# SyncE waits for TensorE's progress before it asks for the weights of the first filling

## The chip, the cores and the metric

The kernel runs on the 8 cores of one Trainium2 chip, each with its own program queue per engine and no exchange between cores. The metric is the device time of one execution in microseconds (us), that of the slowest core. The three timed runs of the kernel before took 333.6, 357.06 and 394.35 us; their median is 357.06 us. The profiled execution, on which all reading below rests, took 331.26 us.

## The reference, cut to what matters

A two-layer decoder trunk in float32 runs for a prompt of 1024 positions (plus 16 meta tokens) and for 8 samples of 4 new positions, with shared weights:

```python
# layer 0
z = rmsnorm(x) @ w_in                      # conv input, two gates, q (8x64), k (2x64), v (2x64)
ya = gate_b * conv_width3(gate_c * xa)     # short causal convolution
yb = sliding_window_attention(q, k, v)     # window 128, per-head norm of q and k, sinks
x = x + concat([ya, yb]) @ w_out
x = x + square(relu(rmsnorm(x) @ w_up[0])) @ w_down[0]
# layer 1
x = x + pool_mix(rmsnorm(x))               # trailing windows 2, 4, 8, 16, then a 256x256 map per group
x = x + square(relu(rmsnorm(x) @ w_up[1])) @ w_down[1]
```

Model width 1024, hidden width 4096. Outputs are the two results and the new states (last keys, values, conv and pooling rows).

## The kernel before, in words

Each core takes 128 prompt positions with their halo and one sample, so that it needs every weight once: 156 blocks of 8 tiles of 128 x 128 float32 (512 KB a block), laid out in memory in the order in which TensorE uses them. Two blocks are a chunk of 1024 KB. On the chip `w_raw` has room for RAW_SLOTS = 12 chunks, used in turn.

All weight requests are made by SyncE, whose queue is the function `_(sp)` printed below; it issues them one behind the other. Blocks 0 to 3 (B_FIRST = 4) come as halves (`first_half`, L315, 256 KB each), mixed with the four pieces of the input `x_cols` (L322, L326). Blocks 4 and 5 come whole (`first_block`, L311). Then come `const` (L329) and, from chunk C_FIRST = 3 on, whole chunks (L343), with the small inputs (conv state, caches, masks, sinks, pooling state) between chunks 4 and 7. None of the requests up to chunk 11 waits for anything. From chunk 12 on, a request waits until its slot is free: `block_done`, which TensorE counts up at the last product of each block, must reach 2 * (c - 11).

TensorE (`_(pe)`) works through the blocks in order. `wait_raw(b)` makes it wait for the block's first half, block or chunk, and `first_products` for the second half. Blocks 0 to 3 give key, value and half of the query for two rows of tiles at a time (`acts` is the scaled input); behind block 3 stands the mean for the first norm (L402), behind block 5 the statistics of the keys (L434, which needs `const`) and the turning of the values (L442), behind blocks 6 and 7 statistics of the queries (L451), behind blocks 8 to 15 the attention. Blocks 18 to 25 are the output projection, 26 to 89 the first MLP, 90 and 91 the pooling map, 92 to 155 the second MLP. Block b of the text is `b` of the loop over BLOCKS; chunk c holds blocks 2c and 2c + 1. Every product is one call of `product` (L384), which the trace shows as two matmuls, so a block is 16 matmul records.

GpSimd issues the small outputs from its own queue; before them it waits for the conv state and the pooling state. Thirty-six matmuls on constant data (L600) run ahead of block 0.

Of the kernel before, what the change touches and what calls it, by code (L numbers as in the profile page):

```python
# [71 lines left out]
RAW_SLOTS = 12  # L72
B_FIRST = 4
# [60 lines left out]
def trunk_program(nc, ins, outs):  # L134
    with ExitStack() as ctx:
        def sem(name):
            return ctx.enter_context(nc.semaphore(name))
# [95 lines left out]
        block_done = sem("block_done")  # L233
# [35 lines left out]
        def raw_block(b):  # L269
            return w_raw[:, (b // CB) % RAW_SLOTS, (b % CB) * BW:(b % CB + 1) * BW]  # L270
# [34 lines left out]
        @block.sync  # L305
        def _(sp):

            stream = ins["stream"]

            def first_block(b):  # L310
                sp.dma_start(raw_block(b), stream[b // CB, :, b % CB * BW:(b % CB + 1) * BW]).then_inc(first_in[b], 16)  # L311

            def first_half(i):
                b, cols = i // 2, slice(BW // 2 * (i % 2), BW // 2 * (i % 2 + 1))
                sp.dma_start(raw_block(b)[:, cols], stream[b // CB, :, b % CB * BW:(b % CB + 1) * BW][:, cols])\  # L315
                    .then_inc(half_in[i], 16)

            for i in range(4):
                first_half(2 * i)
                if i == 0:  # L320
                    sp.dma_start(prm[:, 0:G_ALL], ins["params"]).then_inc(params_in, 16)
                    sp.dma_start(xT[:, 0:2, :], ins["x_cols"][:, 0:2, :]).then_inc(x_in[0], 16)  # L322
                first_half(2 * i + 1)
                if i < 3:
                    k = slice(2 * i + 2, 2 * i + 4)
                    sp.dma_start(xT[:, k, :], ins["x_cols"][:, k, :]).then_inc(x_in[i + 1], 16)  # L326
            for b in range(B_FIRST, CB * C_FIRST):
                first_block(b)
            sp.dma_start(const[:, :], ins["const"]).then_inc(const_in, 16)  # L329
            for c in range(C_FIRST, CHUNKS):  # L330
                if c == 6:
                    sp.dma_start(masks[:, :], ins["masks"]).then_inc(masks_in, 16)
                    sp.dma_start(sinks[:, :], ins["sinks"]).then_inc(sinks_in, 16)
                if c == 5:
                    sp.dma_start(conv_old[:, :, :], ins["conv_state"]).then_inc(conv_state_in, 16)
                    sp.dma_start(k_cache[:, :], ins["k_cache"]).then_inc(caches_in, 16)
                    sp.dma_start(v_cache[:, :], ins["v_cache"]).then_inc(caches_in, 16)
                if c == 7:
                    sp.dma_start(pool_old[:, :, :], ins["pool_state"]).then_inc(pool_state_in, 16)
                if c >= RAW_SLOTS:  # L340

                    sp.wait_ge(block_done, CB * (c - RAW_SLOTS + 1))
                sp.dma_start(w_raw[:, c % RAW_SLOTS, :], stream[c]).then_inc(raw_in[c % RAW_SLOTS], 16)  # L343


            for half in range(4):
                sp.wait_ge(y_ready, 2 * half + 2)
                sp.dma_start(outs["y_cols"][:, 2 * half:2 * half + 2, :], xT[:, 2 * half:2 * half + 2, C_OWN:C_FAR])\
                    .then_inc(y_stored, 16)
            sp.wait_ge(y_stored, 64)  # L350
# [936 lines left out]
```

## Time and profile before

| What | us |
|---|---|
| profiled execution, device time | 331.26 |
| its span on the slowest core (6) | 329.4 |
| spans of the 8 cores | 326.3 to 329.4 |
| TensorE matmuls, busy on core 6 | 321.8 |
| timed runs | 333.6, 357.06, 394.35 |

A span goes from the first to the last instruction of a core. The engine rows give busy time, the timeline gives the start and the length of runs of like instructions, and the rows of DMA issues give the time from SyncE's instruction to the landing of the last byte.

### The profile page before, as it was taken

To read this page: it belongs to the slowest core of one execution; us is meant where nothing else is said; L and a number is where in the kernel's file an instruction comes from. 1 tells how busy PE (TensorE), PEld (TensorE's weight loads), DVE (VectorE), ACT (ScalarE), POOL (GpSimd) and SP (SyncE) were. 2 spreads that over 40 slices of the span, in tenths; PEclk is the share of its full clock that TensorE was granted. 3 is DMA by queue.
4 is the path that set the end of the run, shared out by engine and by line. 5 is a ranking of instruction groups with operands and counts; after the bars stand their busy time and mean duration, and the time that the engine had idled before them with its cause. 6 is when DMAs were issued, how large, how long until landed. Compare 5 with 4: busy or idle time off the path is not lost.

```text
span 329.4 us, 5920 instructions; the slowest of 8 cores (326.3 to 329.4 us)
## 1 busy us (share of the span) xinstructions
PE 321.8 (98%) x2628; PEld 314.9 (96%) x2628; DVE 70.8 (22%) x208; ACT 54.2 (16%) x157; POOL 6.1 (2%) x19
## 2 busy tenths in 40 slices
PE   8789999999999999999999999999999999999996
PEld 6679897999999999999999999999999999999995
DVE  1321696311111111100111111762122110000100
ACT  2324253012111111111111111512112110000000
POOL 1000300100000000000000000000000000000000
PEclk9999999999999999999999999999999999999999
DMA  6999999997999999999998777699999999900000
GB/s 151 275 335 320 330 270 321 341 150 138 316 323 344 326 339 341 335 350 338 332 329 305 262 268 268 226 267 289 291 297 281 298 292 280 316 7 16 2 16 18
DMA packets 15353, 84.87 MB, mean 258 GB/s; under 512 B 2288, under 2 KB 3712, under 8 KB 5728
## 3 DMA queue, kind: packets, MB, share of 16 engines
q1 hardware_dynamic: 15056, 84.10, 81.9%
q0 software_dynamic: 272, 0.39, 0.4%
q8 instruction: 21, 0.34, 0.4%
q14 instruction: 4, 0.03, 0.0%
HBM read 83.72 MB, written 0.93 MB: 257 GB/s over the span
## 4 chain that ended last, share of the span: by engine, by line
PE 93%; DMA 3%; SPq 2%; issue 0%; DVE 0%; DVEq 0%
PE acc L384 90%; DMA w_raw<-in_stream 3%; SPq L315 1%; PE acc L465 1%; PE acc L505 1%; SPq L326 1%; PE acc L491 1%; PE acc L518 0%; PE acc L451 0%; PE acc L402 0%; PE acc L483 0%; PE acc L434 0%; PE acc L498 0%; PE acc L442 0%; SPq L322 0%
## 5 line engine op out<-in xcount | busy, mean ns | idle before, releaser
L384 PE MATMUL acc<-acts,w_raw 128*128 128x147 f32 (+4 forms) x1312 | 164.9, 287 | 2.9 <-DMA w_raw<-in_stream 2.8
L384 PEld LDWEIGHTS acc<-acts,w_raw 128*128 128x128 f32 x1312 | 161.1, 190 | 6.7 <-DMA w_raw<-in_stream 3.3
L384 PE MATMUL acc<-hidden,w_raw 128*128 128x147 f32 (+1 forms) x1024 | 121.9, 282 | 0.0
L384 PEld LDWEIGHTS acc<-hidden,w_raw 128*128 128x128 f32 x1024 | 121.7, 190 | 0.0
L1037 DVE TENSOR_SCALAR s_sb<-acc 128x294 f32<-128x294 f32 (+1 forms) x32 | 14.1, 448 | 88.7 <-PE acc L384 84.7
L844 ACT ACTIVATE hidden<-s_sb 128x294 f32<-128x294 f32 (+1 forms) x32 | 13.7, 436 | 97.0 <-DVE s_sb L1037 97.0
L1044 DVE TENSOR_TENSOR t_sb<-acc,rs 128x147 f32<-128x147 f32 (+1 forms) x16 | 4.9, 303 | 103.9 <-PE acc L384 103.9
L384 PE MATMUL acc<-mix,w_raw 128*128 128x147 f32 x128 | 16.2, 288 | 0.0
L384 PEld LDWEIGHTS acc<-mix,w_raw 128*128 128x128 f32 x128 | 16.1, 190 | 0.0
L671 ACT ACTIVATE acts<-residual,params 128x147 f32<-128x147 f32 (+2 forms) x20 | 7.8, 429 | 35.1 <-DVE residual L1010 18.2
L785 ACT ACTIVATE pool_h<-residual,params 128x4 f32<-128x4 f32 x8 | 2.4, 296 | 49.0 <-DVE residual L1046 49.0
L600 PE MATMUL acc<-busy 128*128 128x256 bf16 x36 | 5.6, 332 | 1.5 <-DVE busy L1090 1.5
L600 PEld LDWEIGHTS acc<-busy 128*128 128x128 bf16 x36 | 4.2, 119 | 2.6 <-DVE busy L1090 1.5
L1046 DVE TENSOR_TENSOR residual<-residual,t_sb 128x147 f32<-128x147 f32 (+1 forms) x16 | 4.9, 305 | 0.6
L686 ACT ACTIVATE probs<-acc,soft 128x256 f32<-128x256 f32 x8 | 3.7, 473 | 6.7 <-DVE soft L901 6.7
L384 PE MATMUL acc<-pool_h,w_raw 128*128 128x162 f32 x32 | 4.7, 300 | 0.0
L384 PEld LDWEIGHTS acc<-pool_h,w_raw 128*128 128x128 f32 x32 | 4.5, 190 | 0.0
L1010 DVE TENSOR_TENSOR residual<-residual,acc 128x294 f32<-128x294 f32 x4 | 1.8, 460 | 11.8 <-PE acc L384 11.8
L374 POOL DMA_DIRECT2D out_pool_new<-tail x1 | 0.6, 558 | 204.6 <-DVE tail L1178 204.6
L777 ACT ACTIVATE ln<-residual 128x294 f32<-128x294 f32 (+1 forms) x8 | 3.4, 420 | 0.0
L786 ACT ACTIVATE pool_h<-residual,params 128x143 f32<-128x143 f32 x8 | 3.2, 400 | 0.0
L1113 DVE TENSOR_SCALAR acts<-residual,params 128x276 f32<-128x276 f32 x4 | 1.5, 365 | 8.0 <-DMA residual<-in_x_cols 8.0
(126 smaller groups left out, 102.3 us busy)
## 6 DMA issues: line engine op xcount, KB each, us to landing
w_raw<-in_stream SPq DMA_DIRECT2D x75, 1024.0 KB, 14.7
w_raw<-in_stream SPq DMA_DIRECT2D x8, 256.0 KB, 9.1
residual<-in_x_cols SPq DMA_DIRECT2D x4, 276.0 KB, 7.0
w_raw<-in_stream SPq DMA_DIRECT2D x2, 512.0 KB, 12.4
out_y_cols<-residual SPq DMA_DIRECT2D x4, 132.0 KB, 2.2
masks<-in_masks SPq DMA_DIRECT2D x1, 266.0 KB, 16.8
const<-in_const SPq DMA_DIRECT2D x1, 128.0 KB, 12.2
out_pool_new<-tail POOLq DMA_DIRECT2D x1, 76.0 KB, 5.1
```

Of the source, the lines that this page charges most:

```text
L315: sp.dma_start(raw_block(b)[:, cols], stream[b // CB, :, b % CB * BW:(b % CB + 1) * BW][:, cols])\
L326: sp.dma_start(xT[:, k, :], ins["x_cols"][:, k, :]).then_inc(x_in[i + 1], 16)
L384: ins_ = nc.tensor.matmul(acc[:, bank, c0:c0 + n], w, x, start=first, stop=last)
L465: ins_ = nc.tensor.matmul(scores_view(g)[:, t, :], qT[rows, t, HALO:HALO + OWN], kT[rows, 0:2 * W], start=True, stop=True)
L600: nc.tensor.matmul(acc[:, 7, 0:2 * W], busy[:, 0:P], busy[:, :], start=True, stop=True)
L671: return nc.scalar.activation(acts[:, k, c0:c0 + width], xT[:, k, c0:c0 + width], ACT.Copy, scale=gain(col + k))
L686: nc.scalar.activation(out[:, t], src[:, t], ACT.Exp, bias=s[:, NM, t:t + 1], accum_out=s[:, SM, t:t + 1])
L777: nc.scalar.activation(ln[:, 0:2 * width].rearrange("p (a n) -> p a n", a=2), xT[:, 2 * p:2 * p + 2, c0:c0 + width], ACT.Square).then_inc( ...
L844: nc.scalar.activation(hid[:, 2 * p:2 * p + 2, 0:n], s_sb[:, (h0 + p) % 2, :, 0:n], ACT.Square)\
L1037: nc.vector.tensor_scalar(s_sb[:, (h0 + p) % 2, :, 0:n], pair_out(PAIR_BANKS[pair0 + p], n), 0.0, None, ALU.max)\
L1044: nc.vector.tensor_tensor(t, acc[:, bank, 0:n], rs2[:, 0:n], ALU.mult).then_inc(down_read[layer], 1)
L1046: nc.vector.tensor_tensor(x, x, t, ALU.add).then_inc(done, 1)
```

## The change

Three waits on `block_done` are added to SyncE's queue; nothing else changes. The two halves of block 3 are asked for once block 0 is done (their place in the queue is behind the last piece of the input). Block 4 is asked for once two blocks are done, block 5 once three are done. A chunk c from 3 to 11 is asked for once c + 1 blocks are done. What stands behind a waiting request in SyncE's queue (`const`, the small inputs, later chunks) waits with it.

```diff
             for i in range(4):
+                if i == 3:
+                    sp.wait_ge(block_done, 1)
                 first_half(2 * i)
...
             for b in range(B_FIRST, CB * C_FIRST):
+                sp.wait_ge(block_done, b - B_FIRST + 2)
                 first_block(b)
...
-                if c >= RAW_SLOTS:
-
+                if c < RAW_SLOTS:
+                    sp.wait_ge(block_done, c + 1)
+                else:
                     sp.wait_ge(block_done, CB * (c - RAW_SLOTS + 1))
                 sp.dma_start(w_raw[:, c % RAW_SLOTS, :], stream[c]).then_inc(raw_in[c % RAW_SLOTS], 16)
```

## Rows read from the trace of the kernel before

**Rows 1.** Page, busy time, share of the span and instructions of each engine, core 6.
```profile
PE 321.8 (98%) x2628; PEld 314.9 (96%) x2628; DVE 70.8 (22%) x208; ACT 54.2 (16%) x157; POOL 6.1 (2%) x19
```
**Rows 2.** Cores: span and mean granted TensorE clock.
```profile
core 0: 328.4 us, clock 0.999
...
core 6: 329.4 us, clock 0.999
core 7: 326.3 us, clock 0.999
```
**Rows 3.** Timeline of TensorE, core 6: start, length, instructions; in brackets idle time before.
```profile
6.99 3.10 PE L384 MATMUL acc<-acts,w_raw 128*128 128x276 f32 x16
11.88 6.00 PE L384 MATMUL acc<-acts,w_raw 128*128 128x276 f32 x32 [1.79 <-DMA w_raw<-in_stream]
18.91 3.13 PE L384 MATMUL acc<-acts,w_raw 128*128 128x276 f32 x16 [1.03 <-DMA w_raw<-in_stream]
...
22.34 4.19 PE L384 MATMUL acc<-acts,w_raw 128*128 128x148 f32 x32
26.37 0.63 PE L434 MATMUL acc<-k_sq,const 128*128 128x276 f32 x2
...
27.27 2.19 PE L384 MATMUL acc<-acts,w_raw 128*128 128x149 f32 x16
...
32.33 0.91 PE L384 MATMUL acc<-acts,w_raw 128*128 128x147 f32 x6
```
**Rows 4.** Timeline of TensorE, cores 7 (two rows) and 0 (one row).
```profile
7.01 11.64 PE L384 MATMUL acc<-acts,w_raw 128*128 128x276 f32 x64
...
22.98 0.63 PE L434 MATMUL acc<-k_sq,const 128*128 128x276 f32 x2
...
8.09 12.11 PE L384 MATMUL acc<-acts,w_raw 128*128 128x276 f32 x64
```
**Rows 5.** Timeline of SyncE's DMA issues, core 6: start, length, line, what is asked for.
```profile
3.07 0.91 SPq L315 DMA_DIRECT2D w_raw<-in_stream  x2
...
7.21 0.82 SPq L326 DMA_DIRECT2D residual<-in_x_cols  x1
8.08 1.43 SPq L315 DMA_DIRECT2D w_raw<-in_stream  x2
...
11.71 1.14 SPq L343 DMA_DIRECT2D w_raw<-in_stream  x2
```
**Rows 6.** DMA issues, core 6, singly (at 0.74, 7.21, 8.08, 11.71): size, us to landing.
```profile
w_raw<-in_stream SPq DMA_DIRECT2D x1, 256.0 KB, 4.0
...
residual<-in_x_cols SPq DMA_DIRECT2D x1, 276.0 KB, 8.1
...
w_raw<-in_stream SPq DMA_DIRECT2D x1, 256.0 KB, 10.8
...
w_raw<-in_stream SPq DMA_DIRECT2D x1, 1024.0 KB, 14.4
```
**Rows 7.** Windows, cores 6 (two rows), 7: engines' busy time, PEclk, DMA share, GB/s.
```profile
8.00:12.00 4.00, 2.21 (x14) 1.82 (x13) 0.72 (x2) 1.08 (x2) 0.00 (x0) 1.00 0.97 223
16.00:20.00 4.00, 2.97 (x17) 2.44 (x16) 1.42 (x4) 0.38 (x1) 0.00 (x0) 1.00 0.97 308
...
8.00:12.00 4.00, 4.00 (x23) 3.49 (x22) 1.69 (x5) 1.96 (x4) 0.00 (x0) 1.00 0.97 294
```
**Rows 8.** Line L343 (one chunk) from 200 to 290 us, cores 6 and 0.
```profile
DMA to landing us min/median/max: 4.9/6.1/7.2
...
DMA to landing us min/median/max: 5.9/6.8/8.6
```
**Rows 9.** Core 0: request of chunk 15, its landing; request of chunk 26 (SyncE's timeline).
```profile
L343 SPq DMA_DIRECT2D w_raw<-in_stream x1: 3468/3468/3468, 32.9 to 32.9; - x1
...
DMA to landing us min/median/max: 45.9/45.9/45.9
...
83.89 0.33 SPq L343 DMA_DIRECT2D w_raw<-in_stream  x1
```

## The prediction

> **What bounds the kernel now.** I read the page's engine rows first: TensorE's matmuls fill 321.8 of 329.4 us on core 6 [rows 1, 2]. Busy matmuls alone don't say where the rest lies, so the timeline of TensorE comes next. On core 6 it stands still twice after the first product, both times for weights: 1.79 us ahead of block 1 and 1.03 us ahead of block 3 [rows 3]. Behind block 3 nothing more waits for a transfer. The rows of two cores say this more sharply. Core 6 begins the key statistics (L434, behind block 5) at 26.37 us and ends at 329.4, 303.0 later; core 7 begins them at 22.98 and ends at 326.3, 303.3 later [rows 2 to 4]. The 3.1 us between the slowest and the fastest core are thus made before block 6, and after it every core runs the same dense 303 us. The change can take time away only in the first 26 us; it can add some there, or later if it lets the stream of weights fall behind.
>
> How much is there to take? Core 7 needs 22.98 - 7.01 = 15.97 us from its first product to L434 and shows no wait [rows 4]. Core 0 begins its first product only at 8.09, so it can't end before 8.09 + 15.97 + 303.2 = 327.3 us. With every wait gone on every core the slowest is at 327.3 in place of 329.4: a gain of 2.1 us, 0.6%.
>
> **The sum's base.** The profiled execution took 331.26 us, 1.9 over its slowest span. The median of the runs shown, 357.06, is 25.8 above it, and the runs spread from 333.6 to 394.35. Nothing in this profile, with a granted clock of 0.999 (the 2.4 GHz level) on the cores shown [rows 2], accounts for that spread, so my sum can't either.
>
> **Block 3 after block 0.** On core 6 block 0 ends at 6.99 + 3.10 = 10.09 [rows 3], and block 3's halves were asked for at 8.08 [rows 5]: the request moves back by 2.0 us. It stands behind the last piece of the input, asked for at 7.21 and landed 8.1 later, at 15.3 [rows 5, 6]; one queue works its requests off about in order, so the later request still has 5.2 us before its turn, and a first half on an empty queue needs 4.0 from issue to landing [rows 6]. It needn't land later than before. Can it land earlier? Before, it landed 10.8 us after 8.08, at 18.9, which is 3.6 us after the input, for 256 KB; yet the core moved 308 GB/s from 16 to 20 us, over four times that [rows 6, 7]. The rest went to blocks 4 and 5 and what follows, asked for close behind. The change asks for block 4 only when two blocks are done, at 11.88 + 3.00 = 14.88. The bounds are 0 and -1.03 us; I take -1.03, because the bytes that ran alongside are the ones held back. The 1.79 us ahead of block 1 stay: its halves are asked for at 3.07 [rows 5], ahead of anything that is held.
>
> **Blocks 4 and 5.** Block 4, asked for at 14.88, is due when block 3 and the mean are done: 17.88 + 3.13 + 0.30 = 21.31, so it has 6.4 us. Block 5 is asked for at 17.88 and due 2.1 after block 4's start, at 23.4: 5.5 us. The trace has no lone 512 KB transfer; the nearest rows are 4.0 for 256 KB and, for 1024 KB, 6.1 on core 6 and 6.8 on core 0 as medians of the stretch where SyncE asks for one chunk at a time [rows 6, 8]. Between them lies about 5: price 0, bounds 0 and 6.8 - 5.5 = 1.3. `const` now stands behind block 5's wait; L434 needs it 4.33 us after block 3's end, about 7.5 us after block 5's request, and block 5's bytes cover it. Without that cover, L434 and all of TensorE's queue behind it would wait.
>
> **Chunk 3, the tight one.** It was asked for at 11.71 and took 14.4 us to land, at 26.1, behind everything else [rows 5, 6]; block 6 began at 27.27. Now SyncE waits until block 3 is done. From there (18.91 + 3.13 = 22.04) to block 6 are 5.23 us [rows 3], whatever the absolute time. A chunk asked for singly took 6.1 (4.9 to 7.2) on core 6 and 6.8 (5.9 to 8.6) on core 0 [rows 8]. So TensorE waits 0.87 us ahead of block 6 on core 6, 1.57 on core 0. Bounds: 0 (4.9 lies inside 5.23) and 8.6 - 5.23 = 3.37. I take the medians, the nearest rows by size and by how the transfer is asked for. A late block 5 would push block 6 as well, so its 1.3 is inside this wait, not on top.
>
> The Trainium skill (DMA: Bandwidth & Descriptors, Rules for kernel authors) says to issue a transfer early, compute, and wait on its semaphore late. That speaks against this change, which shortens chunk 3's cover from 15.6 us to 5.2. The trace agrees as far as it goes: no chunk asked for early made TensorE wait. By that rule alone the sum would have the loss without the gain, 331.26 + 0.87 = 332.1 on core 6.
>
> **Chunks 4 to 11 and the small inputs.** Chunk 4 is asked for one block after chunk 3, about 2.4 us later, and is due at 32.33 - 22.04 = 10.3 us after block 3, or 11.2 with the wait above [rows 3]. Behind chunk 3 at 308 GB/s [rows 7] it lands at 6.1 + 3.4 = 9.5: price 0. Each later chunk is asked for one block later and due two blocks later, so the margin grows. The conv state and the caches stand behind chunk 4, masks and sinks behind chunk 5, the pooling state behind chunk 6. The attention behind block 8 reads them first; chunks 3 to 6 at 3.4 us each are through about 16 us after block 3, and I cost these moves at nothing. If late they hold the softmax, while TensorE still has conv blocks, and GpSimd's output requests, for which nothing waits until the end. From chunk 12 the old waits hold. Later slack: on core 0 chunk 15 landed at 32.9 + 45.9 = 78.8, and block 30, its first use, started about 83.89, when the request of chunk 26 (30 blocks done) went out [rows 9]. 5 us are left; a stream later by 1 to 3 us fits in.
>
> **Sum.** Core 6: 329.4 - 1.03 + 0.87 = 329.2. Core 0: 328.4 + 1.57 = 330.0, and it is now the slowest. With 1.9 around it: **331.8 us**, 0.2% above the profiled 331.26. Its own range, from every wait gone (327.3 + 1.9 = 329.2) to core 0 with 3.37: 329.2 to 333.7.
>
> **Rivals.** *Shared bandwidth, faster.* From 8 to 12 us core 6 moved 223 GB/s while core 7 moved 294 and waited for nothing [rows 7]. If the fast core takes what the slow one lacks, holding its requests helps the slow one, and both waits go: 329.1 us. Against it: core 7 too had asked for its early blocks before block 0 was done, so the 1.79 us hardly move. The Trainium skill (HBM Reference, Specifications (TRN2)) says that the two cores of a domain share its bandwidth. The trace's unequal rates agree with it but don't show which cores are a pair.
>
> *The waits do nothing.* The queue is in order and full until chunk 11, so landing times stay: 331.3 us.
>
> *A late chunk 3, slower.* All eight cores now ask for chunk 3 within about the 3.1 us that lie between them. If it lands as slowly as in the first filling before, 14.4 us after its request, block 6 waits 9.2 us and the time is 331.26 - 1.03 + 9.2 = 339.4. For more than 2% it must land over 12.9 us after the request (5.23 + 6.6 + 1.03 on core 6). Against it: the old 14.4 stood behind blocks 3 to 5 and `const`, which now have landed or nearly so.
>
> A clock that falls in the new wait is no case: with TensorE idle 1.79 us the granted clock stayed at 1.00 [rows 7].
>
> **Chances.** The forecast 0.55, shared bandwidth 0.17, waits that do nothing 0.14: all within 2%, together 0.86. Slower by over 2% (late chunk 3) 0.08. Faster by over 2%, 6.6 us, has no row that could pay for it, since 2.8 us of waits are all there is; 0.06 for what this profile doesn't show. 2% is about what a measurement of this kernel can tell from no change. The range starts at 328.5, under the fast rival's 329.1. Its upper end takes in the late chunk (339.4) and the median of the runs shown with the new wait's worst price, 357.06 + 3.37 = 360.4, since the same spread must be expected of the changed kernel's runs.
>
> **What would show it.** Right: no idle time ahead of block 3 on core 6; SyncE waiting at L315, L311 and L343; a new wait of TensorE for `w_raw` ahead of block 6 of about 1 us; from L434 to the end still 303 us plus that wait. Wrong: a wait ahead of block 4 or 5; the first wait (1.79) gone too; idle time at later chunks; block 3 landing as late as before.

## The result, and the profile after

The changed kernel took **333.73 us** (median of 21 runs, 333.18 to 393.78), the kernel before 331.52 us (median of 21, 330.35 to 394.35) beside it: a ratio of **1.0084, with a 95% interval of 1.0072 to 1.0097**. The change made the kernel 0.84% slower, 2.8 us. Four of these 21 runs of the changed kernel and nine of the other's lie 22 to 64 us higher, with a lower granted clock on the cores of one die or of both; the ratio leaves them out (the medians of the rest are 333.70 and 330.87 us), and the 357.06 us shown first was one of them.

The profiled execution of the changed kernel took 333.70 us, 1.9 over its slowest span. The page's first line and engine rows, and below them the spans and granted clocks of four cores:

```profile
span 331.8 us, 5920 instructions; the slowest of 8 cores (328.3 to 331.8 us)
...
PE 322.9 (97%) x2628; PEld 315.4 (95%) x2628; DVE 70.9 (21%) x208; ACT 54.2 (16%) x157; POOL 6.1 (2%) x19
```

```profile
core 0: 331.2 us, clock 0.999
...
core 3: 331.8 us, clock 0.999
...
core 5: 328.3 us, clock 1.000
...
core 7: 330.7 us, clock 0.999
```

Beside [rows 1] TensorE is busy 1.1 us more, and the span is 2.4 longer. Where the time lies is seen in the timeline of TensorE (start, length, instructions; in brackets the idle time before and what ended it). Core 3, the slowest, then one row each of cores 0, 5 and 7 at the start of block 6:

```profile
8.13 11.63 PE L388 MATMUL acc<-acts,w_raw 128*128 128x276 f32 x64
...
24.56 0.60 PE L446 MATMUL acc<-const,vT 128*128 128x128 f32 x4
26.60 2.29 PE L388 MATMUL acc<-acts,w_raw 128*128 128x149 f32 x16 [1.44 <-DMA w_raw<-in_stream]
...
38.81 6.32 PE L388 MATMUL acc<-acts,w_raw 128*128 128x149 f32 x48
46.60 1.09 PE L495 MATMUL acc<-const,probs 128*128 128x128 f32 x8 [1.46 <-DVE probs L941]
```

```profile
27.45 2.29 PE L388 MATMUL acc<-acts,w_raw 128*128 128x149 f32 x16 [2.11 <-DMA w_raw<-in_stream]
...
25.59 2.29 PE L388 MATMUL acc<-acts,w_raw 128*128 128x149 f32 x16 [0.79 <-DMA w_raw<-in_stream]
...
27.99 2.29 PE L388 MATMUL acc<-acts,w_raw 128*128 128x149 f32 x16 [1.92 <-DMA w_raw<-in_stream]
```

Blocks 0 to 3 now run in one piece on core 3, as they did on core 7 in [rows 4]; no core waits ahead of block 3 any more. In its place **two new waits** stand. Ahead of block 6 (chunk 3) all eight cores wait: 2.11, 1.57, 1.76, 1.44, 1.74, 0.79, 1.84 and 1.92 us on cores 0 to 7. Ahead of the first product with `probs` (the attention weights, L495) five wait for VectorE: 1.46 us on core 3, 0.59 on core 2, 0.15 to 0.26 on three others. The requests of SyncE on core 3 (start, length, line, what is asked for) and, for chunk 3, block 5 and the sinks, size and time to landing:

```profile
11.20 0.80 SPq L315 DMA_DIRECT2D w_raw<-in_stream  x2
14.06 3.19 SPq L311 DMA_DIRECT2D w_raw<-in_stream  x2
...
19.80 2.81 SPq L347 DMA_DIRECT2D w_raw<-in_stream  x2
...
25.30 0.47 SPq L335 DMA_DIRECT2D masks<-in_masks  x1
25.81 0.47 SPq L336 DMA_DIRECT2D sinks<-in_sinks  x1
```

```profile
w_raw<-in_stream SPq DMA_DIRECT2D x1, 1024.0 KB, 6.8
...
w_raw<-in_stream SPq DMA_DIRECT2D x1, 512.0 KB, 4.2
...
sinks<-in_sinks SPq DMA_DIRECT2D x1, 5.0 KB, 12.0
```

Chunk 3 is asked for at 19.80, the end of block 3, and lands at 26.60, the very time at which block 6 begins. The sinks are asked for at 25.81 and land at 37.8, 12.0 us later. The chain of waits (start, length, engine, what) goes through them:

```profile
25.81 11.98 DMA sinks<-in_sinks
37.82 0.18 DVE nsinks L910
38.02 1.24 DVE acc L915
...
45.32 1.24 DVE probs L941
46.60 1.09 PE acc L495 x8
```

A balance by stretches, from the times at which `block_done` counts up, as means over the eight cores, in us (the kernel before: its profile first shown, and the one of its repetition below):

| Stretch | before | before, repeated | changed |
|---|---|---|---|
| start of first product | 7.55 | 7.80 | 7.97 |
| block 0 | 3.05 | 3.06 | 3.05 |
| blocks 1 to 3 | 9.54 | 9.18 | 8.91 |
| blocks 4 and 5 | 4.60 | 4.58 | 4.60 |
| blocks 6 and 7 | 5.50 | 5.50 | 7.38 |
| blocks 8 to 12 | 13.70 | 13.70 | 13.70 |
| blocks 13 to 15 | 10.30 | 10.30 | 10.85 |
| block 16 to the last | 270.2 | 270.2 | 270.2 |
| last block to the end | 3.38 | 3.48 | 3.81 |
| span | 327.76 | 327.77 | 330.49 |

Blocks 6 and 7 cost 1.88 us more, blocks 13 to 15 0.55 more, blocks 1 to 3 give back 0.3 to 0.6: some 2 us of the 2.8 in the mean of the cores. The first product starts 0.2 to 0.4 us later, which the change doesn't touch; in the runs below, with the same first requests, it starts at 7.4 to 8.0. The end was 0.9 to 1.2 us longer on cores 0 to 3 alone (4.2 to 4.5 us), because the landing of the last output took that much more; in the repetition of the kernel before two cores show 4.0 and 4.1 us there, so this is no effect of the change, but the profile's slowest span holds about 1 us of it.

### The profile page after: what moved, and what is told of

Its sections match the earlier page's. It is cut to its first block, busy times and chain, and to the rows that moved or that the text cites. A ratio compares the mean times of both kernels' runs of the same rounds, so it can differ in the third digit from the quotient of the medians.

```text
span 331.8 us, 5920 instructions; the slowest of 8 cores (328.3 to 331.8 us)
## 1 busy us (share of the span) xinstructions
PE 322.9 (97%) x2628; PEld 315.4 (95%) x2628; DVE 70.9 (21%) x208; ACT 54.2 (16%) x157; POOL 6.1 (2%) x19
## 4 chain that ended last, share of the span: by engine, by line
PE 91%; DMA 4%; DVE 3%; SPq 1%; issue 0%; DVEq 0%
PE acc L388 87%; DMA sinks<-in_sinks 4%; PE acc L604 2%; DVE soft L917 1%; DVE acc L915 1%; PE acc L495 1%; PE acc L509 1%; DVE probs L941 0%; PE acc L522 0%; SPq L347 0%; PE acc L406 0%; SPq L339 0%; SPq L340 0%; DVE soft L926 0%; DVE soft L903 0%
## 5 line engine op out<-in xcount | busy, mean ns | idle before, releaser
L604 PE MATMUL acc<-busy 128*128 128x256 bf16 x36 | 6.8, 379 | 1.5 <-DVE busy L1094 1.5
L495 PE MATMUL acc<-const,probs 128*128 128x128 f32 x16 | 2.1, 276 | 1.5 <-DVE probs L941 1.5
L495 PEld LDWEIGHTS acc<-const,probs 128*128 128x128 f32 x16 | 1.8, 140 | 1.7 <-DVE probs L941 1.7
```

Of the source, the lines that this page charges most:

```text
L495: ins_ = nc.tensor.transpose(acc[:, 4 + 2 * i + j, P * t:P * (t + 1)], probs[i][:, t, W * j:W * (j + 1)], ident)
L604: nc.tensor.matmul(acc[:, 7, 0:2 * W], busy[:, 0:P], busy[:, :], start=True, stop=True)
```

## The experiments

The theories, as the expectations call them: the **block-6 wait** is the whole loss; the **late sinks** add to it; the **emptied queue** (with SyncE's lead gone, later chunks come late too); **crowding** (requests that follow each other closely, and so are on their way together, slow each other); the **clock** (it falls in or behind a new wait); the first transfer after a lull is slow. Line numbers differ by a few between kernels. All ratios are against the kernel before, with 95% intervals.

**The kernel before, repeated.** No edit.

> The kernel before once more, for the spread of its cores. Theory (two late inputs: chunk 3 and the sinks): the ratio to itself is 1.000 within 0.2%; the slowest core ends at about 329 us, and cores with a granted clock of 0.995 turn up here too. Rival (the clock: the new idle time of TensorE lowers the granted clock for a moment): the ratio is 1.000 as well, but no core of this kernel shows a clock under 0.998, where the changed kernel had one to three such cores in most of its runs.

Measured 1.0001 (0.9992 to 1.0011), 330.76 us. The waits of its early blocks move from core to core: in this profile the one ahead of block 3 is 0.48 us on core 1 and 0.92 on core 4, where core 6 had 1.03 [rows 3] and core 4 0.89 before. The gain that the change could take is thus spread thinly, and no single core's row is "the" cost.

**The parts of the change.** First the held early requests alone, chunks 3 to 11 free:

```diff
-                if c < RAW_SLOTS:
-                    sp.wait_ge(block_done, c + 1)
-                else:
+                if c >= RAW_SLOTS:
                     sp.wait_ge(block_done, CB * (c - RAW_SLOTS + 1))
```

> The waits ahead of blocks 3, 4 and 5 stay, those of chunks 3 to 11 are taken out. Theory (two late inputs): ratio 0.995 to 1.001, since block 5 and const have 5.5 us of cover, chunk 3 is asked for behind const when three blocks are done (3 us sooner than in the changed kernel) and lands about 7 us later, just in time (0 to 0.5 us of wait ahead of block 6). Rival (an emptied queue: every request held back loses transfer time that the stream never regains): 1.004 to 1.008, as the queue is empty between block 3 and block 5 as before.

Measured 1.0053 (1.0036 to 1.0070). Chunk 3 now goes out about 1 us behind block 5. On core 1 (timeline of TensorE, blocks 5 and 6; then the landing of block 5 in this kernel, 6.7 us, and in the changed one, 3.8 us):

```profile
23.84 2.28 PE L386 MATMUL acc<-acts,w_raw 128*128 128x148 f32 x16 [1.48 <-DMA w_raw<-in_stream]
...
27.91 2.29 PE L386 MATMUL acc<-acts,w_raw 128*128 128x149 f32 x16 [0.88 <-DMA w_raw<-in_stream]
```

```profile
w_raw<-in_stream SPq DMA_DIRECT2D x1, 512.0 KB, 6.7
```

```profile
w_raw<-in_stream SPq DMA_DIRECT2D x1, 512.0 KB, 3.8
```

That is above the expected range and in that of the emptied queue. So the block-6 wait is not the whole loss: freeing chunk 3 moves part of it ahead of block 5, where the changed kernel had 0.34 us on one core only. Crowding has rows, and core 1 is its plainest: over the eight cores block 5 landed in 4.5 to 6.7 us (5.3 in the mean) with chunk 3 asked for 0.8 to 1.5 us behind it, and in 3.6 to 5.6 us (4.3) in the changed kernel, where chunk 3 followed 2.9 us behind.

Then the wait of block 3 alone (`if i == 3` kept, the other two waits taken out):

```diff
             for b in range(B_FIRST, CB * C_FIRST):
-                sp.wait_ge(block_done, b - B_FIRST + 2)
                 first_block(b)
...
-                if c < RAW_SLOTS:
-                    sp.wait_ge(block_done, c + 1)
-                else:
+                if c >= RAW_SLOTS:
```

> The kernel before with the wait ahead of block 3 alone; what stands behind it in SyncE's queue (blocks 4 and 5, const, chunk 3 and on) is asked for some 2 to 4 us later than before, then without a stop. Theory (cover: a held transfer lands 6 to 8 us after its request, and whichever is due sooner than that is late): block 3 has 7 us, blocks 4 and 5 over 8 us, so neither waits; chunk 3, asked for at about 13.5 us, stands behind blocks 3 to 5 and lands at 25 to 27, 0 to 1 us late on some cores; block 3's old waits (up to 1.0 us) go: ratio 0.998 to 1.003. Rival (an emptied queue, lost time that never comes back): 1.002 to 1.006.

Measured 1.0022 (1.0005 to 1.0039). Everything else goes out right behind block 3. No wait ahead of block 3, but 0.85 us ahead of block 4 on core 1 and 1.57 ahead of block 6 on core 5 (TensorE's timeline, cores 1 and 5): the wait of block 3 by itself gains nothing, it moves.

```profile
21.50 4.45 PE L385 MATMUL acc<-acts,w_raw 128*128 128x148 f32 x32 [0.85 <-DMA w_raw<-in_stream]
...
27.11 2.29 PE L385 MATMUL acc<-acts,w_raw 128*128 128x149 f32 x16 [1.57 <-DMA w_raw<-in_stream]
```

And the waits of chunks 3 to 11 alone (both early waits taken out):

```diff
             for i in range(4):
-                if i == 3:
-                    sp.wait_ge(block_done, 1)
                 first_half(2 * i)
...
             for b in range(B_FIRST, CB * C_FIRST):
-                sp.wait_ge(block_done, b - B_FIRST + 2)
                 first_block(b)
```

> The kernel before with the waits of chunks 3 to 11 alone; blocks 3, 4 and 5 and const are asked for as early as before. Theory (cover): chunk 3, asked for when four blocks are done, has 5.2 us and lands 6 to 8 us after its request, so block 6 waits 0.9 to 2.5 us as in the changed kernel, and the sinks are as late as there: ratio 1.004 to 1.009; block 3's old waits of 0.5 to 1.0 us on one or two cores may come back. Rival (chunk 3 is slow because block 5 and const are still on their way): its landing falls to about 6 us, block 6 waits under 1 us, 1.002 to 1.004.

Measured 1.0074 (1.0057 to 1.0092). Block 3's wait is back (1.19, 1.03 and 1.32 us on cores 1, 3 and 6), block 6 waits less (0 to 0.99 us), and the wait for `probs` is the largest item, 0.64 to 2.36 us on six cores (TensorE, cores 6 and 2):

```profile
18.36 3.13 PE L385 MATMUL acc<-acts,w_raw 128*128 128x276 f32 x16 [1.32 <-DMA w_raw<-in_stream]
...
45.80 1.09 PE L492 MATMUL acc<-const,probs 128*128 128x128 f32 x8 [2.36 <-DVE probs L938]
```

This run also tells why chunk 3 is slow in the changed kernel. It is asked for at the same point here (block 3 done), with chunk 4 the same 2.5 us behind it; only what stands ahead of it was asked for earlier. It landed 4.7 to 6.3 us after its request, 5.4 in the mean, in place of 6.4 to 8.0 and 7.1. On cores 0, 2, 4 and 7 block 5 and `const` had landed before the request, and it took 4.7 to 4.8 us, inside the 5.2 of cover (so the first transfer after a lull is not slow as such); on the others the last of them landed 0.2 to 0.6 us after it, and it took 5.4 to 6.3 (L344, cores 0 and 1):

```profile
DMA to landing us min/median/max: 4.8/4.8/4.8
...
DMA to landing us min/median/max: 6.3/6.3/6.3
```

In the changed kernel block 5 and `const` were on their way for 1.3 to 3.2 us after chunk 3's request on every core, since they had been held as well. The recorded rival (chunk 3 is slow because they are still on their way) is thus borne out in its landing and its wait of under 1 us; its ratio of 1.002 to 1.004 isn't, because the wait for `probs` is longer (blocks 13 to 15 take 11.4 us in the mean, 1.1 more than before).

The losses don't add: 0.53 and 0.74% for the two halves of a change that costs 0.84%, and 0.22% for block 3's wait, which is part of the first half.

**One cost at a time.** Chunk 3 alone set free in the changed kernel:

```diff
-                if c < RAW_SLOTS:
+                if c == C_FIRST:
+                    pass
+                elif c < RAW_SLOTS:
```

> As the changed kernel, but chunk 3 alone is asked for without a wait, behind const. Theory (two late inputs): the wait of 0.8 to 2.1 us ahead of block 6 goes or falls under 0.5, and since chunks 4 and 5 and the sinks follow sooner, the wait at the turning of the probabilities falls too: ratio 0.999 to 1.003 against 1.0084. If chunk 3 is the only cause of the late sinks the second wait goes wholly, else 0.5 us of it stay. Rivals (an emptied queue; the clock): 1.005 to 1.008, as eight of nine chunk waits and the idle queue stay.

Measured 1.0062 (1.0044 to 1.0080), where 0.999 to 1.003 was expected. As in the first part, block 5 pays: on core 1 TensorE's timeline has 2.11 us of idle time ahead of block 5 and still 0.78 ahead of block 6.

Masks and sinks asked for behind chunk 3:

```diff
-                if c == 6:
+                if c == 4:
                     sp.dma_start(masks[:, :], ins["masks"]).then_inc(masks_in, 16)
```

> As the changed kernel, but masks and sinks are asked for between chunks 3 and 4 in place of between chunks 5 and 6. Theory (two late inputs): block 6 still waits 0.8 to 2.1 us, the wait at the turning of the probabilities (0.15 to 1.46 us where it showed) goes: ratio 1.004 to 1.007. Rival (the block-6 wait is the whole loss, and the second wait lies on cores that are not the slowest): 1.008, no change. Rival (the clock): 1.008.

Measured 1.0077 (1.0062 to 1.0091), not told apart from the changed kernel. The wait for `probs` is gone on all eight cores, so its cause is shown: the late request of masks and sinks, of which the chain above names the sinks. But the 271 KB now run ahead of chunk 4, and block 8 waits 0.3 to 0.9 us on three cores; blocks 8 to 12 take 14.06 us in the mean where the changed kernel has 13.70. The stall went on to the next transfer.

**The size of the lead.** Every wait from block 4 on asks for one block less:

```diff
             for b in range(B_FIRST, CB * C_FIRST):
-                sp.wait_ge(block_done, b - B_FIRST + 2)
+                sp.wait_ge(block_done, b - B_FIRST + 1)
                 first_block(b)
...
                 if c < RAW_SLOTS:
-                    sp.wait_ge(block_done, c + 1)
+                    sp.wait_ge(block_done, c)
```

> As the changed kernel, but each wait from block 4 on asks for one block less (block 4 at one done, block 5 at two, chunk c at c): 2.9 us more cover for blocks 4 and 5, about 2.9 for chunk 3 and 2 to 2.5 for the chunks behind it. Theory (cover): block 5 has 8.4 us and chunk 3 8.2, against landings of 6 to 8 us: waits ahead of block 6 of 0 to 0.5 us, sinks in time or 0.3 us late: ratio 0.998 to 1.003. Rival (an emptied queue; the clock): 1.005 to 1.008, as every request is still held.

Measured 0.9984 (0.9975 to 0.9993). This is the run that settles the cause. Its landings of chunk 3 are no shorter than in the changed kernel: 7.8 us on core 4, 8.3 on core 5 (first two lines, landing time from the request of line L347; then TensorE's timeline on core 4). The request goes out one block, about 3 us, earlier, and on core 4 neither block 6 nor the product with `probs` has idle time ahead of it (over the eight cores none waits ahead of block 6, one waits 0.44 us for `probs`, and one 0.85 us ahead of block 3):

```profile
DMA to landing us min/median/max: 7.8/7.8/7.8
...
DMA to landing us min/median/max: 8.3/8.3/8.3
```

```profile
25.75 2.19 PE L388 MATMUL acc<-acts,w_raw 128*128 128x149 f32 x16
...
44.03 1.04 PE L495 MATMUL acc<-const,probs 128*128 128x128 f32 x8
```

Blocks 6 and 7 take 5.55 us in the mean, as before. Every request is still held, so the emptied queue falls: pacing as such costs nothing, 3 us of missing cover did.

The same kernel on another chip, for its 0.16%:

> The kernel with each wait from block 4 on one block earlier, once more: 0.9984 again (0.997 to 0.9995) if the gain is one of the kernel, above 0.9995 if it was one of the lot of runs.

Measured 1.0001 (0.9993 to 1.0010). The gain didn't repeat. With masks and sinks behind chunk 4 as well (`if c == 5`):

> As the kernel with each wait one block earlier, but masks and sinks are asked for behind chunk 4 (ahead of the caches) in place of behind chunk 5. Theory (the late sinks are a loss of their own): the wait at the turning of the probabilities, 0.44 us on one core there, is gone on all cores, chunk 5 lands 0.8 us later and still has margin: ratio 0.997 to 0.9985. Rival (what is left is set by the start alone): 0.9984, no difference.

Measured 0.9994 (0.9982 to 1.0005), where 0.997 to 0.9985 was expected. No core waits for `probs`, and one waits 0.36 us ahead of block 6. No version here is shown to beat the kernel before.

Two blocks less (blocks 4 and 5 wait for block 0, chunk c for c - 1):

```diff
-                sp.wait_ge(block_done, b - B_FIRST + 2)
+                sp.wait_ge(block_done, 1)
...
-                    sp.wait_ge(block_done, c + 1)
+                    sp.wait_ge(block_done, c - 1)
```

> As the changed kernel, but block 4 and block 5 are asked for once block 0 is done and chunk c once c - 1 blocks are done: one more block of cover than the kernel with each wait one block earlier (0.9984). Theory (cover first, then crowding: once a transfer has over about 8 us, more cover gives nothing, and requests that follow closely slow each other as they did with the wait ahead of block 3 alone): between that kernel and the one with block 3's wait alone, 0.998 to 1.002, waits ahead of blocks 4 to 6 of 0 to 0.5 us on a core or two. Rival (the more cover the better): 0.996 to 0.9984, no wait on any core.

Measured 1.0019 (1.0004 to 1.0034). More lead is not better than one block's: requests stand closer, and single cores wait up to 1.45 us ahead of blocks 4 to 6.

**Chunk 3 as two transfers.** Blocks 6 and 7 as whole blocks of 512 KB, held like blocks 4 and 5:

```diff
-C_FIRST = 3
+C_FIRST = 4
...
-            sp.dma_start(const[:, :], ins["const"]).then_inc(const_in, 16)
+                if b == 5:
+                    sp.dma_start(const[:, :], ins["const"]).then_inc(const_in, 16)
```

> As the changed kernel, but chunk 3 comes as two blocks of 512 KB (block 6 asked for when four blocks are done, block 7 when five are), const behind block 5 as before. Theory (cover, and the landing grows with the size): block 6 lands 5 to 6 us after its request, the wait ahead of it falls from 0.8 to 2.1 us to 0 to 0.8; block 7 has some 5 us too and may wait up to 1 us in its place; the sinks stay late: ratio 1.003 to 1.007. Rival (the first transfer after a lull is slow whatever its size): block 6 still waits 0.8 to 2.1 us, ratio 1.008 or more.

Measured 1.0132 (1.0105 to 1.0160), the slowest, where 1.003 to 1.007 was expected. Block 6 landed 4.6 us after its request on core 2 and needed no wait; block 7, with chunk 4 right behind it, took 7.3, and TensorE stood 1.89 us. Over the eight cores block 6 took 4.1 to 6.2 us (5.0 in the mean) and kept two cores waiting, 0.35 and 0.90 us; block 7 took 4.0 to 7.4 (6.2) and kept five waiting, 1.40 to 2.07 us. The lines are the two landings and block 7 in TensorE's timeline; then one window (its stretch and length in us, busy time of PE, PEld, DVE, ACT and POOL, granted clock, DMA share, GB/s).

```profile
w_raw<-in_stream SPq DMA_DIRECT2D x1, 512.0 KB, 4.6
...
w_raw<-in_stream SPq DMA_DIRECT2D x1, 512.0 KB, 7.3
```

```profile
29.61 3.03 PE L389 MATMUL acc<-acts,w_raw 128*128 128x149 f32 x16 [1.89 <-DMA w_raw<-in_stream]
```

```profile
31.00:32.00 1.00, 1.00 (x7) 1.00 (x6) 0.00 (x0) 0.00 (x0) 0.00 (x0) 0.50 1.03 397
```

The granted clock is 0.50 there, the 1.2 GHz level, and block 7's products take 3.03 us in place of 2.29.

**The clock.** The same is plainest in the run with early sinks. Its cores 0 and 5 both begin block 6 at 27.75, after waits of 2.08 and 2.01 us; the products take 3.65 us on the one and 2.29 on the other (TensorE's timeline, then core 0's windows as above):

```profile
27.75 3.65 PE L388 MATMUL acc<-acts,w_raw 128*128 128x149 f32 x16 [2.08 <-DMA w_raw<-in_stream]
...
27.75 2.29 PE L388 MATMUL acc<-acts,w_raw 128*128 128x149 f32 x16 [2.01 <-DMA w_raw<-in_stream]
```

```profile
28.00:29.00 1.00, 1.00 (x8) 1.00 (x8) 0.00 (x0) 0.00 (x0) 0.00 (x0) 0.75 0.87 301
29.00:30.00 1.00, 1.00 (x6) 1.00 (x6) 0.00 (x0) 0.00 (x0) 0.00 (x0) 0.50 0.91 279
30.00:31.00 1.00, 1.00 (x6) 1.00 (x6) 0.00 (x0) 0.00 (x0) 0.00 (x0) 0.50 0.94 307
31.00:32.00 1.00, 1.00 (x4) 0.84 (x4) 0.00 (x0) 0.00 (x0) 0.00 (x0) 0.54 0.72 215
32.00:33.00 1.00, 1.00 (x9) 0.95 (x8) 0.00 (x0) 0.72 (x2) 0.00 (x0) 1.00 0.90 219
```

Work resumes at 27.75; by the means of the windows the clock falls near 28.5 and is back at full speed near 31.9. These 3.4 us at half speed lose 1.7 us. The timed runs list each core's mean granted clock. In the changed kernel's comparison 28 of 136 entries (17 runs of 8 cores) are below 0.997, and those cores' spans are 331.7 us in the mean against 329.9 of the others; in the repetition of the kernel before none of 96, in the two runs with one block's more lead none of 176. The slowest core's median is 331.8 us over all entries and 330.8 over those at 0.997 or more: by this estimate up to 1.0 us of the 2.8 goes with the clock (with fewer cores left, the slowest of them is lower for that alone).

To test it, 12 products on constant data fill the wait ahead of block 6 (they go to a bank that is free then, and their results are not used):

```diff
                     turn_v()
+                    for _ in range(12):
+                        nc.tensor.matmul(acc[:, 1, 0:2 * W], busy[:, 0:P], busy[:, :], start=True, stop=True)
```

> As the changed kernel, but 12 of the matmuls on constant data (0.11 to 0.12 us each where the trace shows them at full clock, some 1.4 us together) stand ahead of block 6, where TensorE waits for chunk 3 anyway; they write a bank that is free there. They compute nothing that is used. Theory (late chunk 3 and sinks, and on about one core in five the granted clock falls to half for some us after a wait near 2 us, which makes the slowest core 1.0 us later): the idle stretch ahead of block 6 shrinks to under 1 us, block 6 starts as late as before, and the share of cores with a clock under 0.997 (28 of 136 in the changed kernel's runs) falls to under 0.07: ratio 1.004 to 1.0065. Rival (the low clocks have another cause, or come from the softmax wait): the share stays near 0.2, ratio 1.008 to 1.010 where the 1.4 us outlast the wait on some cores.

Measured 1.0067 (1.0048 to 1.0086). None of 48 entries is below 0.997, so it is the idle time that brings the clock down. In time the gain isn't resolved: the interval overlaps that of the changed kernel, whose ratio is 0.0017, or 0.6 us, higher. The filler takes 1.47 us of the wait, 0.61 us are left idle on core 7 (TensorE), and blocks 6 and 7 are no shorter (7.74 us in the mean).

```profile
25.44 1.47 PE L642 MATMUL acc<-busy 128*128 128x256 bf16 x12
27.52 2.29 PE L388 MATMUL acc<-acts,w_raw 128*128 128x149 f32 x16 [0.61 <-DMA w_raw<-in_stream]
```

## Why the prediction was wrong

It forecast 331.8 us, +0.2% against its base and so no measurable change; the comparison shows +0.84%. The median of 333.73 lies inside the range, but that says little, as its upper end had been set for the spread of the runs; it is above the forecast's own range by a hair (whose upper end was 333.7). Point by point:

- **Block 3 after block 0** held: the idle time ahead of block 3 is gone on every core. The reason given, that the bytes beside it are held back, isn't isolated: with block 3's wait alone block 4 is asked for right behind, and no core waits ahead of block 3 either. The gain was read off one core, too: in the mean blocks 1 to 3 gain 0.3 to 0.6 us, not 1.03.
- **The first wait stays**, as predicted (1.02 us on core 2, 0.27 on core 1). The rival of shared bandwidth, by which it would have gone as well, falls; so does the one by which the waits do nothing.
- **Blocks 4 and 5** at price 0 held but for 0.34 us on core 0: block 5 landed in 3.6 to 5.6 us, 4.3 in the mean and longest on core 0, where about 5 was estimated.
- **Chunk 3, the tight one**, is the step that failed first: the wait came where it was forecast, but was mis-sized. It took 6.1 and 6.8 us, the medians of [rows 8], and so 0.87 and 1.57 us of wait. Chunk 3 landed 8.0, 6.9, 7.1, 6.8, 7.1, 6.4, 7.2 and 7.2 us after its request on cores 0 to 7, on the two cores of [rows 8] (6 and 0) nearer to the maxima there (7.2 and 8.6) than to the medians, and the waits were 0.79 to 2.11, 1.65 in the mean. What it had wrong is the state of the queue: blocks 3 to 5 and `const` "have landed or nearly so", it says of the moment of the request. By its own figures block 5, asked for at 17.88 and about 5 us on its way, was not: block 3 is done at 17.88 + 3.13 = 21.0. In the run the later of block 5 and `const` landed 1.3 to 3.2 us after the request, and where they had landed before it, in the run with the chunks' waits alone, chunk 3 took 4.7 to 4.8 us and cost nothing. The rule of the Trainium skill (DMA: Bandwidth & Descriptors, Rules for kernel authors), to issue a transfer early and wait late, spoke against the change, and the runs agree: 5.2 us of cover lost, one block's more lead didn't.
- **Chunks 4 to 11 and the small inputs** at price 0 failed for the small inputs. The text said that the attention behind block 8 reads them first, and that the queue is through about 16 us after block 3. It didn't look up when the softmax wants the sinks. In the kernel before `nsinks`, the first step on them, runs at 34.3 us on core 6 (rows of this tile), which is 12.3 us after block 3's end (22.04). In the changed kernel it runs 18.0 us after it on core 3 (19.8 to 37.8) and TensorE loses 1.46 us; on core 1 it runs 16.7 us after it and TensorE loses nothing. The 16 us were thus no cover, they were the edge. For the weights the price of 0 held: no chunk from 4 on is waited for in the changed kernel.
- **"A clock that falls in the new wait is no case"** failed. One row, 1.79 us idle at a clock of 1.00 [rows 7], was read as a rule. Of the 34 waits over 1.3 us behind the first block in the profiles here, three (1.89, 1.99 and 2.08 us) were followed by a fall, others as long (2.01, 2.11, 2.41) were not. It costs about 1.7 us where it comes, and some core had it in 15 of the 17 runs counted above.
- **The dense rest** held: from block 16 to the last 270.2 us in all three columns of the balance.
- **The late chunk 3** of the slower rival (14.4 us) was right in its sign and mechanism and far off in size.

The misses of chunk 3 and of the clock point the same way: a new wait was priced by a median or a single row, while the metric is the slowest of eight cores, and it takes the worst of eight draws. The small inputs were put at nothing without a look at when they are needed.

What stays open: why chunk 3 takes so much longer for what stands ahead of it. In the changed kernel a core moved only 66 to 332 GB/s from 22 to 24 us, with chunk 3 asked for 1.3 us or more before and the last of block 5 and `const` landed at 21.4 to 22.7, against 246 to 373 from 24 to 26 us. How far the eight cores, which ask within 1.5 us of each other (each by the start of its own span), slow one another no run here shows.

## What to carry to other kernels

When a request is held back, compare the distance to its first use with the longest landing time that the trace shows for its size, not with the median: the slowest core draws from the tail. Ask what will still be on its way when the request goes out, above all if that is held back too: chunk 3 landed in 4.7 to 4.8 us with nothing ahead of it and in 6.4 to 8.0 with block 5 and `const` ahead. List everything that stands behind the held request in the same queue, the small inputs above all, and look up in the trace at what time each is first read. And where a new idle time near 2 us of TensorE can arise, add the clock to its price (1.7 us where it fell here).

## What the runs showed of the hardware

- Transfers on their way together in one queue made each other land later, the one ahead as well as the one behind. Block 5 took 4.3 us in the mean of eight cores with 1024 KB asked for 2.9 us behind it and 5.3 with them 0.8 to 1.5 us behind (3.8 and 6.7 on core 1). Chunk 3 took 4.7 to 4.8 us where everything ahead of it had landed and 6.4 to 8.0 where 512 and 128 KB were still on their way. The prediction had taken the queue to work its requests off about in order.
- The granted clock can fall to 0.50 (the 1.2 GHz level) behind an idle time of 1.9 to 2.1 us and stay there for 3.4 us; with the same idle time it often doesn't.
- The landing of the last output varied by about 1 us between executions, on several cores of a die together (4.2 to 4.5 us from the last block to the end on cores 0 to 3 of the changed kernel's profile, 3.2 to 3.3 on cores 4 to 7; SyncE's last wait is 3.0 us on core 3 and 1.7 on core 5).
